# Sample RWKV states read in eight pieces inside the projection turns, gates applied in the last turns, chunks cut one by one

## The diff under test

The sample RWKV states are read in eight pieces of 256 KB, in turns 61 to 68. Two new buffers lie in columns of `pa`; ScalarE issues the load of a piece one turn ahead and waits there for the piece two before. The small sample vectors that the reads need are made in turns 56 to 59 and no longer in 67 to 71. The four old steps go, and step 9 moves to turn 69. Both gatings are halved and put into the last two turns, but for one half behind them; conditioning moves behind the first chunk. ScalarE's high cuts and VectorE's low cuts of finished chunks go between the chunks, and not all at the end.

```diff
+VEC0, READ0, READS = 56, 61, 8
-        samp_seen = [part(big, HI_AT, 32, C), h[:, :, :].rearrange("p j t -> p (j t)")[:, 0:2048].rearrange("p (v k) -> p v k", k=C)]
-        samp_u = part(big, WORK + 2048, 32, C)
+        samp_seen = [pa[:, 2 * NT + 4 * n:2 * NT + 4 * n + 4, P:2 * P] for n in range(2)]
+        samp_u = part(cva, Q_TILES * 3 * NS, 4, P)
...
# TensorE
-                            pe.wait_ge(g_taken.sem, g_taken.at(H_B))
+                            pe.wait_ge(ends_taken.sem, ends_taken.at(1))
...
-                            pe.wait_ge(ends_taken.sem, ends_taken.at(1))
+                            pe.wait_ge(svt_ready.sem, svt_ready.at(1))
...
-                        if t - SAMP0 < 7:
-                            samples(t - SAMP0)
+                        if t - VEC0 < 4:
+                            samples(t - VEC0)
+                        if t - SAMP0 == 6:
+                            samples(6)
...
# ScalarE
+                    def load_read(q):
+                        for g in range(2):
+                            rows = I["state_rwkv_wkv"][l].rearrange("b (j g) v k -> g (b j) (v k)", g=2)[g]
+                            act.dma_start(samp_seen[q % 2][64 * g:64 * g + 64, :, :],
+                                          rows[:, 512 * q:512 * q + 512].rearrange("p (j f) -> p j f", f=P)).then_inc(samp_in[q % 2].sem, samp_in[q % 2].one())
...
                         dense(t)
+                        if 0 <= t - READ0 + 1 < READS:
+                            if t > READ0:
+                                act.wait_ge(read_done.sem, read_done.at(t - READ0))
+                            load_read(t - READ0 + 1)
...
                     act.wait_ge(lin_done.sem, done((l, *TILES[PROJ - 1])))
-                    for vh in range(2):
-                        for g in range(2):
-                            load_sample(samp_seen, samp_in, vh, g)
...
                     for c in range(NC):
-                        for done_c in range(NC - 1 if c == NC - 1 else 0):
-                            post_cut(done_c)
+                        if c == NC - 1:
+                            post_cut(NC - 2)
...
                             post_scale(c)
+                            if c:
+                                post_cut(c - 1)
...
# VectorE
+                    def read_state(q):
+                        kk_t, wr_t = (v.unsqueeze(1).unsqueeze(1).to_broadcast([P, 4, 2, C]) for v in (svt[:, 1, :], ssm_t[:, 0, :]))
+                        st, u = (v.rearrange("p j (v k) -> p j v k", k=C) for v in (samp_seen[q % 2], samp_u))
+                        kept = [ssm[:, n, 8 * q:8 * q + 8].rearrange("p (j v) -> p j v", v=2) for n in range(2)]
+                        dve.wait_ge(samp_in[q % 2].sem, samp_in[q % 2].next(dve, 2))
+                        settle(tt(u, st, kk_t))
+                        dve.tensor_reduce(kept[0], u, AX_X, ALU.add)
+                        settle(tt(st, st, wr_t))
+                        dve.tensor_reduce(kept[1], st, AX_X, ALU.add).then_inc(read_done.sem, read_done.one())
+                        dve.wait_ge(read_done.sem, read_done.at(q + 1))
+
                     def sample_step(s):
-                        if 5 <= s < 9:
-                            vh, n = divmod(s - 5, 2)
-                            by = (svt[:, 1, :], ssm_t[:, 0, :])[n]
-                            if n == 0:
-                                dve.wait_ge(samp_in[vh].sem, samp_in[vh].next(dve, 2))
-                            settle(tt(samp_u, samp_seen[vh], bm(by, 32)))
-                            settle(dve.tensor_reduce(ssm[:, n, 32 * vh:32 * vh + 32], samp_u, AX_X, ALU.add))
...
+                    def gate_prompt(n):
+                        dve.wait_ge(silu_tanh.sem, silu_tanh.at(n + 1))
+                        ts = slice(4 * n, 4 * n + 4)
+                        pa_y = pa[:, ts, 0:NPR]
+                        settle(stt(pa_y, gates[:, ts, 0:NPR], 1.0, pa_y, ALU.add, ALU.mult))
+
+                    def gate_rows(n):
+                        dve.wait_ge(silu_tanh.sem, silu_tanh.at(n + 3))
+                        ts = slice(4 * n, 4 * n + 4)
+                        settle(stt(zs[:, ts, :], gates[:, NT + 4 * n:NT + 4 * n + 4, :], 1.0, zs[:, ts, :], ALU.add, ALU.mult))
...
-                        samples(t - SAMP0)
-
-                    conditioning(ADA_FFN, ADA_MIX)
-                    gate_of(1)
-                    scales(2)
-                    gate_of(2)
-                    dve.wait_ge(silu_tanh.sem, silu_tanh.at(4))
-                    settle(stt(zs[:, :, :], gates[:, NT:2 * NT, :], 1.0, zs[:, :, :], ALU.add, ALU.mult))
-                    pa_y = pa[:, 0:NT, 0:NPR]
-                    settle(stt(pa_y, gates[:, 0:NT, 0:NPR], 1.0, pa_y, ALU.add, ALU.mult))
+                        if t - VEC0 < 4:
+                            samples(t - VEC0)
+                        if 0 <= t - READ0 < READS:
+                            read_state(t - READ0)
+                        if t == READ0 + READS:
+                            sample_step(9)
+                        if t - SAMP0 in (4, 7):
+                            samples(t - SAMP0)
+                        if t >= TURNS - 2:
+                            gate_prompt(t - TURNS + 2)
+                        if t == TURNS - 1:
+                            gate_rows(0)
+                    gate_rows(1)
...
                         if c == NC - 1:
                             post(NC - 2)
+                            post_low(NC - 3)
                             sample_vn()
-                            sample_step(8)
-                            sample_step(9)
                             post(NC - 1)
-                            for done_c in range(NC - 1):
-                                post_low(done_c)
+                            post_low(NC - 2)
                             sample_step(12)
...
                         if c == 0:
-                            dve.wait_ge(gw_pe.sem, gw_pe.at(2 + NC))
-                        if c < NC - 1:
-                            sample_step(5 + c)
+                            conditioning(ADA_FFN, ADA_MIX)
+                            gate_of(1)
+                            scales(2)
+                            gate_of(2)
                         if 0 < c < NC - 1:
                             post(c - 1)
+                        if c == NC - 2:
+                            post_low(c - 2)
```

More of the change, by code:

```diff
@@ L434, in build @@
         samp_in = [signal(f"samp_in{n}", 16) for n in range(2)]
+        read_done = signal("read_done")
         samp_done = signal("samp_done")
@@ L1716, in samples @@
                             act.wait_ge(swa_ready.sem, swa_ready.next(act))
+                            act.activation(sv[:, 0, :, :].rearrange("p b j -> p j b"), swa[:, 0:NT, :], ACT.Exp, scale=-EXP_MHALF).then_inc(s_act.sem, s_act.one())
+                        if s == 5:
                             act.wait_ge(sg_done.sem, sg_done.next(act))
-                            act.activation(sv[:, 0, :, :].rearrange("p b j -> p j b"), swa[:, 0:NT, :], ACT.Exp, scale=-EXP_MHALF).then_inc(s_act.sem, s_act.one())
                             act.activation(g_eg_s[:, :, :], banks[5][:, 0:64].rearrange("p (n b) -> p n b", n=H_B), ACT.Exp).then_inc(sg_taken.sem, sg_taken.one())
@@ L1798, in _ @@
                             head_rows(t - HEAD0)
-                        if t - SAMP0 < 7:
-                            samples(t - SAMP0)
+                        if t - VEC0 < 4:
+                            samples(t - VEC0)
+                        if t == SAMP0:
+                            samples(5)
                         silus(t - SILU0)
@@ L2250, in samples @@
                             tt(samp_bonus, v_s, banks[6][:, 64:128].rearrange("p (j b) -> p j b", j=NT)).then_inc(s_sv.sem, s_sv.one())
-                        if s == 4:
+                        if s == 3:
                             dve.wait_ge(svt_ready.sem, svt_ready.next(dve))
@@ L2257, in samples @@
                             dve.tensor_reduce(ssm_c[:, 0:2], ssm_t[:, 1:3, :], AX_X, ALU.add)
+                        if s == 4:
+                            dve.wait_ge(g_taken.sem, g_taken.at(H_B))
                             for w, first in enumerate((8, 0)):
```

## The computation

```python
h = sub_in(x, 1)
pa, pb, pg = split_cols(h @ w_in, [A_COLS, B_COLS, 2 * D_MODEL])
ya, shift_new, wkv_new = rwkv7_branch(pa, shift0, wkv0, ...)
yb, conv_new, ssm_new = gdn_branch(pb, conv0, ssm0, ...)
g_a, g_b = jnp.split(jax.nn.sigmoid(pg), 2, axis=-1)
merged = (g_a * ya + g_b * yb) @ w_out
x = sub_out(x, merged, 1, 1.0)

def rwkv7_step(S, inp):          # S: (B, 16 heads, 64 values, 64 keys)
    r, w, k, v, kk, b = inp
    sa = jnp.einsum('bhvk,bhk->bhv', S, -kk)
    S = S * w[:, :, None, :] + sa[..., None] * b[:, :, None, :] + v[..., None] * k[:, :, None, :]
    y = jnp.einsum('bhvk,bhk->bhv', S, r)
    return S, y
```

## Where the time went without the edit

| what | value |
|---|---|
| median of three runs | 2109.6 us |
| the profiled execution's own time | 2120.1 us |
| its span | 2118.4 us |
| TensorE busy | 1952.8 us (92%) |
| VectorE busy | 1248.9 us (59%) |
| ScalarE busy | 939.3 us (44%) |
| granted TensorE clock, mean | 0.949 |
| mixing turns end and chunk section begins, layer 0 | near 750 us |
| output projection begins, layer 0 | 811.7 us |

### Profiler output for the unedited kernel

How to read it: one execution, slowest core, us unless ns; L and a number is a source line. 1 busy time by engine, 2 the same in 40 slices (tenths; PEclk the granted TensorE clock), 3 DMA queues, 4 the chain that set the end, 5 groups by cost and what they waited for, 6 DMA issues and landing times.

```text
span 2118.4 us, 45367 instructions
## 1 busy us (share of the span) xinstructions
PE 1952.8 (92%) x19408; PEld 1762.3 (83%) x19408; DVE 1248.9 (59%) x2135; ACT 939.3 (44%) x1834; POOL 4.9 (0%) x30
## 2 busy tenths in 40 slices
PE   6999989899999997899999999988899989879998
PEld 4899968788878876788989998878898778669898
DVE  3455356665445575677556655566654565758863
ACT  3334464344456434333444444544445653343343
POOL 0000000000000000000000000000000000000000
PEclk8999999999999898899999999999899998889999
DMA  7777765556464456698656665544534345267773
GB/s 257 229 228 212 213 172 151 159 145 169 120 177 127 130 150 159 178 265 238 191 158 185 182 176 165 162 123 125 140 103 139 100 117 140 82 138 223 231 199 113
DMA packets 580070, 353.37 MB, mean 167 GB/s; under 512 B 44004, under 2 KB 539654, under 8 KB 578318
## 3 DMA queue, kind: packets, MB, share of 16 engines
q1 hardware_dynamic: 490634, 302.74, 49.7%
q10 hardware_dynamic: 89236, 47.74, 9.1%
HBM read 332.27 MB, written 18.50 MB: 166 GB/s over the span
## 4 chain that ended last, share of the span: by engine, by line
PE 72%; DVE 11%; DMA 7%; ACT 5%; issue 3%; ACTq 3%; SPq 0%; DVEq 0%
PE bank L881 69%; DMA ring<-in_ffn_up 2%; DVE far L1931 2%; DVE ring_r L733 2%; DMA ring<-in_w_ada 2%; ACT w_hi_r L725 1%; DMA far<-in_state_gdn_ssm 1%; DVE big L1931 1%; PE bank L659 1%; ACTq L572 1%; DVE far L1934 1%; PE bank L646 1%; DMA far<-t_blocks 1%; ACTq L627 1%; DVE big L608 1%
## 5 line engine op out<-in xcount | busy, mean ns | idle before, releaser
L881 PE MATMUL bank<-big_r,w_hi_r 128*128 128x264 f32 x4160 | 1082.5, 295 | 37.5 <-DVE h_r L1934 22.7
L881 PE MATMUL bank<-big_r,ring_r 128*128 128x264 f32 (+1 forms) x3456 | 1001.1, 290 | 0.0
L881 PEld LDWEIGHTS bank<-big_r,w_hi_r 128*128 128x128 f32 x4160 | 756.1, 193 | 105.1 <-issue 78.7
L881 PE MATMUL bank<-h_r,w_hi_r 128*128 128x264 f32 x2752 | 804.1, 292 | 0.0
L733 DVE TENSOR_TENSOR ring_r<-ring,w_hi_r 128x1024 fp32r<-128x1024 f32 (+2 forms) x440 | 524.5, 1195 | 466.2 <-ACT w_hi_r L725 462.1
L725 ACT CAST w_hi_r<-ring 128x1024 fp32r<-128x1024 f32 (+2 forms) x440 | 452.3, 1028 | 498.2 <-PE bank L881 262.3
L881 PEld LDWEIGHTS bank<-big_r,ring_r 128*128 128x128 f32 (+1 forms) x3456 | 669.9, 194 | 1.0
L881 PEld LDWEIGHTS bank<-h_r,w_hi_r 128*128 128x128 f32 x2752 | 537.7, 195 | 1.2
L881 PE MATMUL bank<-big,far 64*64 64x64 f32 (+2 forms) x1440 | 106.6, 260 | 0.0
L881 PE MATMUL bank<-ring,c 128*32 128x256 f32 x1152 | 95.4, 413 | 9.4 <-DMA ring<-in_w_ada 6.4
L1931 DVE TENSOR_TENSOR big<-big,bank 128x264 f32<-128x264 f32 (+2 forms) x138 | 62.8, 458 | 56.1 <-PE bank L881 44.2
(11 more groups left out here) (283 smaller groups left out, 1843.7 us busy)
## 6 DMA issues: line engine op xcount, KB each, us to landing
ring<-in_ffn_up SPq DMA_DIRECT2D x176, 512.0 KB, 4.6
ring<-in_w_in SPq DMA_DIRECT2D x148, 512.0 KB, 3.7
ring<-in_w_ada SPq DMA_DIRECT2D x144, 512.0 KB, 4.0
ring<-in_ffn_down SPq DMA_DIRECT2D x64, 512.0 KB, 4.3
far<-in_state_gdn_ssm ACTq DMA_DIRECT2D x28, 512.0 KB, 5.7
ring<-in_ffn_down SPq DMA_DIRECT2D x32, 384.0 KB, 3.5
ring<-in_w_out SPq DMA_DIRECT2D x16, 512.0 KB, 4.7
out_sample_gdn_ssm<-far ACTq DMA_DIRECT2D x16, 512.0 KB, 4.1
```

What stands on the lines that cost most here:

```text
L881: return pe.matmul(out, lhsT, rhs, start=start, stop=stop)
```

## Expected

It took TensorE to bound most turns, but not around the chunks. Two layers of 5 + 4.5 - 3.5 us gave 12 us off 2109.6, so 2097.5 us, range 2085 to 2111.

## On the chip

Slower: a run takes 0.71% more time than it did.

The kernel with the change takes 2124.35 us (median of four runs, 2121.26 to 2129.56) against 2110.51 us before (four runs, 2106.55 to 2113.05). The ratio is 1.0071, with a 95% interval of 1.0049 to 1.0093: slower by 13.8 us. Measured again beside other kernels it took 2133.38 us against 2112.88, ratio 1.0113 (1.0074 to 1.0152).

The account below looks back on a forecast made before the run.

Parts of the forecast that it names:

- The wait for the first GDN state: Start of the chunk section: TensorE waits for a state queued behind 2 MB; moving those loads gains 5 us per layer.
- The tail: VectorE chain from 795.2 to 811.7 us that nothing overlaps: 5.7 us go out, 4.5 us gained per layer.
- the new wait: Behind the last chunk: ScalarE and TensorE must still deliver its root, about 1.2 us of new waiting.
- The cost in the turns: Eight turns with reads: 2.6 to 2.9 us each, mostly fitting VectorE's 3.8 us idle; 3.5 us charged per layer.
- The other side: ScalarE's wait for the previous read ties its turn to VectorE's: 1.5 us or more a turn, near 2115 us; slower 0.12.

## Afterwards

### Why the prediction was wrong

**The main cause.** The change is 13.8 us slower (2124.35 against 2110.51 us) because ScalarE waits, at the head of its turns 62 to 67, for the read that VectorE does last in the turn before, and only then issues two loads, and only then starts the work that VectorE needs for its own turn. The turns become a serial round trip of 8.3 us and more (turn 63: 8.3 us against 7.5 before), and turns 61 to 68, the eight with a read, grow from 62.0 to 74.8 us in layer 0 and from 60.0 to 74.5 us in layer 1. With the same wait and the same issues moved to the end of ScalarE's turn the eight turns take 65.7 and 64.8 us and the kernel 2108.6 us. That is what the order cost; it does not make the change a gain, since the kernel of before, timed beside it, took 2112.9 us (ratio 0.9985, 0.9968 to 1.0001).

**The parts of the loss.** The eight turns are turns 61 to 68, layer 0 / layer 1, in us, from one trace each; the last column is the median time of the kernel. The rows were timed in four sessions, in which the kernel of before took 2110.5 to 2112.9 us, so the turns are the finer measure.

| what ScalarE and VectorE do there | eight turns | kernel |
|---|---|---|
| before | 62.0 / 60.0 | 2110.5 |
| no loads, no arithmetic | 62.1 / 60.2 | 2105.6 |
| loads, issues and wait, no arithmetic | 62.1 / 60.5 | 2104.7 |
| arithmetic alone | 66.0 / 65.2 | 2111.7 |
| arithmetic, issues at the head, no wait for the read | 66.5 / 66.4 | 2110.0 |
| arithmetic, wait at the head, no issues | 68.2 / 68.0 | 2114.9 |
| all, wait at the head, issues at the end | 67.9 / 68.2 | 2114.9 |
| all, wait and issues at the end | 65.7 / 64.8 | 2108.6 |
| the change: wait, then issues, at the head | 74.8 / 74.5 | 2124.4 |

The arithmetic costs 3.9 and 5.0 us over the turns without reads, the wait about 2.2 and 2.8 more, and the issues behind the wait 6.9 and 6.3 more. The last term is near 5 x 1.3 = 6.5 us: six turns have a wait with two issues behind it, and in five of them, 62 to 66, the chain of waits runs through the issues in both layers. The parts do not add as separate charges would: without the wait the issues cost 0.5 and 1.2 us, without the arithmetic both are free.

**The wait for the first GDN state: mechanism right, 5 us only once.** The prediction took 5 us a layer from moving 2 MB of loads away from it. From the inversion end to the second chunk's new values layer 0 went from 21.7 to 16.8 us in the first trace of the change, 4.9 us; in layer 1, and in most stages of the other traces, the new value was 18.5 us, which is 3.5 us less than layer 1's 22.0 us before. There TensorE's first two groups of products took 9.0 us together (2.70 + 6.28 in layer 1 of the change), where before and in layer 0 of the change they took 7.3 (2.61 + 4.71), and it is their end that VectorE's copies now wait for. The prediction also had these copies end 2.5 us earlier, by the gatings done ahead; in layer 0 of the change they ended 0.5 us earlier, as TensorE had become the limit.

**The tail: mechanism right, the new wait mis-sized.** 5.7 us of VectorE's work did leave the chain behind the last chunk, but VectorE then waited for ScalarE's root of that chunk for 3.05 us (4.31 us in layer 0 of the kernel with wait and issues at the end of ScalarE's turn, where TensorE's sum of squares took 2.06 us and not 1.10), and not 1.2 us. The gain was 2.6 and 1.8 us a layer, and not 4.5. Both gains together were 7.5 and 5.2 us in the change and mostly near 5 us a layer in the other traces; 9.5 was predicted.

**The cost in the turns: the step that failed.** The prediction charged 3.5 us a layer, since VectorE idles 3.8 us in a turn and its 2.8 us of reads would mostly fit. For VectorE's work by itself that was nearly the right size (3.9 and 5.0 us). What failed was to count idle time as slack when it is a hand-over within the same turn (VectorE still stood idle for 19.3 us of the eight turns of layer 0, after 25.4 us before), and to put ScalarE's two issues and its wait for the reads into the 3.5 us without adding up the round trip that they close: 2.8 us of reads, 1.3 us of issues, some 2.8 us of ScalarE's work and 1.4 us of VectorE's head work make 8.3 us, more than the 7.5 us of this turn before. The measured charge was 12.8 and 14.5 us.

**The other side.** The prediction did name this lockstep as the strongest way to a slower kernel, with 1.5 us or more a turn and a time near 2115 us, but gave slower only 0.12. Measured were 1.6 and 1.8 us a turn. The 2115 us were some 9 us short, 3.3 us in the turns (27.3 us in all and not 24) and the rest in the gains, as it set the full 9.5 us a layer against the loss. They also lay outside the range of 2085 to 2111 us, so the range left out the forecast's own strongest rival.

**What was not the cause.** The transfers: with all loads and no arithmetic the eight turns were 62.1 us, and in the change no read began late for a piece. The vectors made early and the gatings in the last turns: with neither loads nor arithmetic the stretch from turn 55 to the inversion end was 145.9 and 138.5 us, against 146.0 and 141.2 before. TensorE's clock in these turns: turns 63 and 64 took the same 8.3 and 9.5 us in both layers of the change, at a granted clock of 1.00 and 0.89 in layer 0 and of 0.86 and 0.76 in layer 1.

The Trainium skill, DMA: Bandwidth & Descriptors, section "Issuing engines are not separate DMA queues", says that what a second issuing engine saves is the sequencer's time to initiate a transfer, "which is usually small relative to the DMA itself". The trace of the change agrees on the size: an issue took 0.63 us and its piece landed 3.9 us after it (medians of the 16 of layer 0). Yet the 1.3 us of two issues a turn were free or nearly so in four of the kernels, and cost 6 to 7 us a layer where they stood in a serial chain, so the place decides.

What stays open: the exact share of the wait (2.2 to 3.4 us a layer: 68.2 / 68.0 against 66.0 / 65.2 without loads, 67.9 / 68.2 against 65.7 / 64.8 with them), and why two executions of the same kernel differ by some 10 us. The traces show TensorE's same work at another mean granted clock (0.96 and 0.94 over 877.3 and 887.4 us), and no run here separates the cause.

### What to carry to other kernels

Before an engine is made to wait for another at the head of its turn, add up the round trip that this closes: the other's work behind which it waits, whatever stands behind the wait, and the work that the other needs next. Here the sum of 8.3 us was over the 7.5 us of the turn and became its new length; idle time of the waiting engine in the old trace doesn't count against it. A wait that only guards a buffer, and the issue behind it, belong at the end of the turn, where they cost this kernel nothing: with the same instructions there it took 15.7 us less, and its eight turns were no longer than with the arithmetic alone (65.7 / 64.8 against 66.0 / 65.2 us).

### What the runs showed of the hardware

In these traces a transfer issued on ScalarE's queue held up nothing while the engine had work at hand, and stood in full ahead of the next operation where it had none. In the kernel with the wait at the head and the issues at the end the two issues of a turn ran beside ScalarE's copies:

```profile
653.90 0.38 ACT L1685 ACTIVATE big<-bank 128x256 f32<-128x256 f32 x1 [2.32 <-DVE svx L2297]
...
654.19 0.60 ACTq L1717 DMA_DIRECT2D big<-in_state_rwkv_wkv  x1
654.43 0.37 ACT L1706 ACTIVATE big<-bank,tks 128x128 f32<-128x128 f32 x1
...
654.83 0.63 ACTq L1717 DMA_DIRECT2D big<-in_state_rwkv_wkv  x1
654.94 0.39 ACT L1706 ACTIVATE big<-bank,tks 128x128 f32<-128x128 f32 x1
```

They took 0.60 and 0.63 us, and 0.60 and 0.64 in the change, where ScalarE stood idle through both and the first operation behind them started some 50 ns after the second. The issues stand at the end of that turn's program and yet run in the midst of its arithmetic: the issuing goes on past arithmetic that is not finished. The Trainium skill, Advanced Engine Details and Errata, section "Sequencer Loop", says that a sequencer pushes engine instructions into a queue of the engine, where they wait; the trace agrees, with copies running at 654.43 and 654.94 us while the sequencer issues.

TensorE's speed also moved stage times by as much as many edits would. The same products at the start of the chunk section took 2.61 + 4.71 us in layer 0 of the change and 3.17 + 5.80 us in layer 0 of the kernel with wait and issues at the end of ScalarE's turn, with a mean granted clock of 0.90 and 0.80 over the 17 us around them, full clock being 2.4 GHz and the lower of its two levels 1.2 GHz. Before, it was 0.89 and 0.90 there in the two layers; in the nine other traces it was 0.80 in 15 of the 18 such stretches. So a gain behind a stage of TensorE is read from more than one trace.
